# Expert rows through memory, and one stream of expert slabs, in a two-layer decoder trunk

## What was changed

An expert's input rows now lie in memory. After routing, GpSimd scatters each normed row, with the gain already in it, to two rows of a scratch tensor (cleared in layer 0). SyncE fetches the next expert's 128 rows (XT) at slab 18, TensorE turns them by 8 transposes behind slab 24, ScalarE casts the high part and VectorE takes the rest at slabs 26 and 29, into a second pair of buffers. Expert 0 is still gathered by one-hot products. The output rows of experts 0 to 6 are stored to a second scratch tensor; GpSimd fetches each token's two rows in expert 7, and VectorE weights and adds them there. Expert 7's rows still go through the one-hot products, and VectorE adds both parts at the end. The order of slabs is a, b, d of the unit before, across expert boundaries, with no break; the hardware loop has two experts a turn, and experts 0 and 7 stand outside. Weights are packed on the host as slabs, 8 KB in a row per partition, one DMA each (experts: two DMAs before). Matmuls with zeros into unused banks stand at each mixer's start, between the norm transposes of the two token blocks, and in routing.

```diff
+XT_LOAD, XT_TURN, XG_CAST = 18, 24, (26, 29)
...
+                    for e in range(NE):
+                        sp.dma_start(xg_dram[e * T:e * T + SLOTS, :].rearrange("s (k n) -> s k n", n=P),
+                                     zeros.unsqueeze(1).to_broadcast([P, D // P, P])).then_inc(xg_zero, 16)
...
+            def moe_load(i, at, n):
+                slot = (BASE_MOE + n - 1) % NSLOT
+                sp.wait_ge(slabs_used, i * MOE_SLABS + (BASE_MOE + n - NSLOT))
+                sp.dma_start(RING[:, slot, :].unsqueeze(1), moe_v[:, bass.ds(at, 1), :]).then_inc(slab_in[slot], 16)
+            def load_expert(i, e, alone, ahead):
+                for m in range(MOE_SLABS):
+                    if alone and m == 2:
+                        continue
+                    moe_load(i, e * MOE_SLABS + m, m + (alone and m < 2))
+                    if ahead and m == XT_LOAD:
+                        if alone:
+                            sp.wait_ge(scattered, 16 * 2 * TB)
+                        else:
+                            sp.wait_ge(ga_ps, i * 2 + 2)
+                        sp.dma_start(XT[:, :].unsqueeze(1), xg_v[0:SLOTS, bass.ds(e + 1, 1), :]).then_inc(xt_in, 16)
+            def load_last(i, e):
+                moe_load(i, e * MOE_SLABS + (MOE_SLABS + 2), MOE_SLABS)
+            load_expert(0, 0, True, True)
+            with sp.Fori(1, NE - 1) as e:
+                load_expert(e, e, False, True)
+            load_expert(NE - 1, NE - 1, False, False)
+            load_last(NE - 1, NE - 1)
...
-            def norm_transpose(i):
+            def zero_bank(n):
+                return nc.tensor.matmul(bank[n][:, :], zeros, CST[:, 0:512], start=True, stop=True)
+            def norm_transpose(i, between=None):
                 for b in range(TB):
+                    if b and between:
+                        between()
...
+                norm_transpose(1, lambda: [zero_bank(5 + n % 2) for n in range(5)])
...
-                gt_waits(0)
-                ye_waits(0)
-                for c in range(4):
-                    t = nc.tensor.matmul(bank[4 + c][:, :], GT[:, 0:P], YE[:, 0:512], start=True, stop=False,
-                                         skip_group_check=True)
-                    if c < 2:
-                        t.then_inc(mm_used, 1)
+                for n in range(3):
+                    zero_bank(5 + n % 2)
...
+            def turn(i):
+                pe.wait_ge(xt_in, i * 16)
+                pe.wait_ge(xg_done, i * 2)
+                for h in range(2):
+                    for k in range(4):
+                        at = (4 * h + k) * P
+                        t = nc.tensor.transpose(bank[4 + h][:, k * SLOTS:(k + 1) * SLOTS], XT[:, at:at + P],
+                                                ident[0:SLOTS, 0:SLOTS])
+                    t.then_inc(ga_ps, 1)
...
+            def item(i, par, alone, ahead):
+                for m in range(MOE_SLABS):
+                    kind, u = moe_slab(m)
+                    n = place(alone, m)
+                    if alone and m == 2:
+                        continue
                     if m < 2:
                         pe.wait_ge(xg_done, i * 2 + (m + 1))
-                        if ahead:
-                            gather(i + 1, 0)
+                    pe.wait_ge(slabs_used, i * MOE_SLABS + (BASE_MOE + n))
                     if kind == "d":
                         pe.wait_ge(at_done, i * UNITS + (u + 1))
+                        if u == 0 and not alone:
+                            pe.wait_ge(ye_done, i)
+                        down(n, u % UNITS)
                     else:
-                        if kind == "a" and u >= 2:
+                        if kind == "a" and (u >= 2 or not alone):
                             pe.wait_ge(at_done, i * UNITS + (u - 1))
-                gt_waits(i + 1)
-                if ahead:
-                    gather(i + 1, 1)
-                ye_waits(i + 1)
-                for b in range(TB):
-                    for c in range(2):
-                        t = nc.tensor.matmul(bank[4 + 2 * b + c][:, :], GT[:, b * P:(b + 1) * P],
-                                             YE[:, c * 512:(c + 1) * 512], start=False, stop=False, skip_group_check=True)
-                    t.then_inc(acc_ps, 1)
+                        gate_up(par, n, kind, u)
+                        if kind == "a" and (u >= 1 or not alone):
+                            transposes(i, u - 1)
+                    if ahead and m == XT_TURN:
+                        turn(i + 1)
...
+            def last(i, g, first):
+                transposes(i, UNITS - 1, g)
+                pe.wait_ge(slabs_used, i * MOE_SLABS + (BASE_MOE + MOE_SLABS))
+                pe.wait_ge(at_done, i * UNITS + UNITS)
+                down(MOE_SLABS, UNITS - 1)
+                pe.wait_ge(gt_done, g + 1)
+                pe.wait_ge(ye_done, i + 1)
+                for b in range(TB):
+                    for c in range(2):
+                        t = nc.tensor.matmul(bank[4 + 2 * b + c][:, :], GT[:, b * P:(b + 1) * P],
+                                             YE[:, c * 512:(c + 1) * 512], start=first, stop=False, skip_group_check=True)
+                    t.then_inc(acc_ps, 1)
...
+                item(0, 0, True, True)
+                with pe.Fori(0, NE // 2 - 1) as h:
+                    item(h * 2 + 1, 1, False, True)
+                    item(h * 2 + 2, 0, False, True)
+                item(NE - 1, 1, False, False)
+                last(NE - 1, 0, True)
...
+            def gathered(i, par, h, bk):
+                act.wait_ge(ga_ps, i * 2 + (h + 1))
+                nc.scalar.copy(XGH[par][:, 4 * h:4 * h + 4, :], bank[bk][:, 0:4 * SLOTS].rearrange("p (k s) -> p k s", k=4))\
+                    .then_inc(xgh_done, 1)
+            def rows_out(i):
                 act.wait_ge(mm_used, i * MOE_SLABS + (MOE_SLABS + 2))
                 for c in range(2):
                     t = nc.scalar.copy(YE[:, c * 512:(c + 1) * 512], bank[2 + c][0:SLOTS, :])
                 t.then_inc(ye_done, 1)
+            def item(i, par, first, alone, ahead):
+                for m in range(MOE_SLABS):
+                    if alone and m == 2:
+                        continue
+                    n = place(alone, m)
+                    if n > first:
+                        act.wait_ge(mm_used, i * MOE_SLABS + (n - NSPLIT))
+                        high_part(i, n)
+                    if m % 3 == 1 and (m > 1 or not alone):
+                        silu(i, m // 3 - 1, alone)
+                    if m == 5 and not alone:
+                        rows_out(i - 1)
+                        act.wait_ge(ye_done, i)
+                        act.dma_start(y_v[:, bass.ds(i - 1, 1), :], YE[:, :].unsqueeze(1)).then_inc(y_out, 16)
+                    if m == 20 and not alone:
+                        act.wait_ge(y_out, i * 16)
+                    if ahead and m in XG_CAST:
+                        gathered(i + 1, 1 - par, XG_CAST.index(m), 4 + XG_CAST.index(m))
+            def last(i):
+                act.wait_ge(mm_used, i * MOE_SLABS + (MOE_SLABS - NSPLIT))
+                high_part(i, MOE_SLABS)
+                silu(i, UNITS - 1)
+                act.wait_ge(mm_used, i * MOE_SLABS + MOE_SLABS)
+                for c in range(2):
+                    t = nc.scalar.copy(YE[:, c * 512:(c + 1) * 512], bank[2 + c][0:SLOTS, :])
+                t.then_inc(ye_done, 1)
...
-                    square_out(3, (4, 5, 6, 7), b, (acc_ps, TB * (NE - 1) + b + 1))
+                    act.wait_ge(rstd_done, norm_count(False, 3, b))
+                    for h in range(2):
+                        act.wait_ge(f_done, 2 * b + h + 1)
+                        t = nc.scalar.activation(XN[:, b, h * 512:(h + 1) * 512], YG[b][0][:, h * 512:(h + 1) * 512],
+                                                 ACT.Square, accum_out=STAT[:, 2 * b + h:2 * b + h + 1])
+                    t.then_inc(sq_done, 1)
...
-            nc.gpsimd.memset(GT[:, :], 0.0).then_inc(gt_done, 1)
-            pool.wait_ge(gt_done, 1)
-            nc.gpsimd.memset(YE[:, :], 0.0).then_inc(ye_done, 1)
+            pool.wait_ge(xg_zero, 16 * NE)
+            pool.wait_ge(idx_done, 1)
+            for b in range(TB):
+                for c in range(2):
+                    nc.gpsimd.indirect_dma_start(xg_dram[:, :], bass.IndirectOffsetOnAxis(IDX[:, c, b:b + 1], 0),
+                                                 XN[:, b, :], None).then_inc(scattered, 16)
+            pool.wait_ge(idx_done, 2)
+            pool.wait_ge(y_out, 16 * (NE - 1))
+            for b in range(TB):
+                for c in range(2):
+                    nc.gpsimd.indirect_dma_start(YG[b][c], None, y_dram[:, :],
+                                                 bass.IndirectOffsetOnAxis(IDY[:, c, b:b + 1], 0)).then_inc(yg_in, 16)
...
+                    STT(XN[:, b, :], X[:, b, :], RSTD[:, b:b + 1], GF, ALU.mult, ALU.mult).then_inc(xn_done, 1)
...
```

(222 more changed lines are left out.)

193 lines of the change are left out of this document (99 added, 94 removed).

## The computation

```python
def swiglu(h, wg, wu, wd):
    return (jax.nn.silu(h @ wg) * (h @ wu)) @ wd

def moe_swiglu(h, router, wg, wu, wd):        # t: 256 x 1024, wg[e]: 1024 x 3584
    logits = t @ router
    top_v, top_i = lax.top_k(logits, TOP_K)
    gates = jax.nn.softmax(top_v, axis=-1)
    comb = jnp.einsum('nk,nke->ne', gates, jax.nn.one_hot(top_i, N_EXPERTS))
    for e in range(N_EXPERTS):
        out = out + comb[:, e:e + 1] * swiglu(t, wg[e], wu[e], wd[e])

# in each layer
    h = rmsnorm(x, norm_ffn_pre[i])
    x = x + rmsnorm(f, norm_ffn_post[i])      # f: swiglu or moe_swiglu of h
```

## Baseline

| | before |
|---|---|
| median of 3 runs | 1537.65 us (1537.05 to 1538.46) |
| profiled execution, its own time | 1536.09 us |
| its span | 1534.3 us |
| TensorE matmul busy | 1476.3 us (96%) |
| VectorE busy | 1226.0 us (80%) |
| ScalarE busy | 857.8 us (56%) |
| chain that ended last, on TensorE | 90% |
| of it gate/up products (L780), down products (L769) | 40%, 20% |
| HBM read | 418.54 MB, 273 GB/s over the span |
| WL subtraction, 128 x 2048, VectorE (L1537) | 336 times, 2288 ns each |
| WH cast, 128 x 2048, ScalarE (L1043) | 336 times, 1908 ns each |

### Its profile

The page is one execution under the profiler, slowest core; times in us unless marked ns, Lnnn a source line. Parts: engine busy times, 40 slices in busy tenths (PEclk is TensorE's granted clock), DMA queues, the critical chain, the costliest instruction groups (busy, mean ns, idle before and its releaser), DMA issues.

```text
span 1534.3 us, 20425 instructions
## 1 busy us (share of the span) xinstructions
PE 1476.3 (96%) x7090; PEld 1191.0 (78%) x7090; DVE 1226.0 (80%) x1302; ACT 857.8 (56%) x755; POOL 70.4 (5%) x89
## 2 busy tenths in 40 slices
PE   7998999997998899999999999999999999999996
PEld 5663999986674688888878888888888887888885
DVE  6953575643863699899899989989989998998996
ACT  4152434322151477577767757757666775776774
POOL 1501000002410000000000000000000000000000
PEclk9999899998999799999999999999999999999999
DMA  9323555561223499999999999999999999999992
GB/s 334 108 83 125 191 186 179 185 179 55 84 83 124 141 360 368 332 358 367 366 318 366 368 319 365 369 319 363 367 341 345 365 368 318 364 369 318 366 366 79
DMA packets 315717, 420.35 MB, mean 274 GB/s; under 512 B 12256, under 2 KB 280704, under 8 KB 315536
## 3 DMA queue, kind: packets, MB, share of 16 engines
q1 hardware_dynamic: 314896, 417.50, 80.3%
q10 hardware_dynamic: 576, 2.10, 0.4%
q0 software_dynamic: 192, 0.07, 0.0%
HBM read 418.54 MB, written 1.08 MB: 273 GB/s over the span
## 4 chain that ended last, share of the span: by engine, by line
PE 90%; DVE 5%; issue 1%; ACT 1%; POOL 1%; DMA 1%; SPq 0%; DVEq 0%; POOLq 0%; ACTq 0%
PE bank L780 40%; PE bank L769 20%; PE bank L702 8%; PE bank L682 4%; PE bank L656 4%; PE bank L452 3%; PE bank L459 2%; PE bank L737 2%; PE bank L799 2%; PE bank L791 2%; PE bank L508 1%; DMA CST<-consts 1%; PE bank L493 1%; PE bank L587 1%; PE bank L714 0%
## 5 line engine op out<-in xcount | busy, mean ns | idle before, releaser
L1537 DVE TENSOR_TENSOR WL<-RING,WH 128x2048 fp32r<-128x2048 f32 x336 | 768.0, 2288 | 62.8 <-ACT WH L1043 54.7
L1043 ACT CAST WH<-RING 128x2048 fp32r<-128x2048 f32 x336 | 640.9, 1908 | 290.9 <-PE bank L780 234.3
L780 PE MATMUL bank<-WH,XGH 128*128 128x512 f32 x896 | 362.4, 404 | 0.2 <-DVE XGL L1518 0.2
L780 PE MATMUL bank<-WH,XGL 128*128 128x512 f32 x896 | 350.5, 391 | 0.0
L780 PE MATMUL bank<-WL,XGH 128*128 128x512 f32 x896 | 348.8, 389 | 0.0
L780 PEld LDWEIGHTS bank<-WH,XGL 128*128 128x128 f32 x896 | 168.1, 188 | 37.2
L780 PEld LDWEIGHTS bank<-WL,XGH 128*128 128x128 f32 x896 | 168.7, 188 | 33.6 <-issue 1.7
L780 PEld LDWEIGHTS bank<-WH,XGH 128*128 128x128 f32 x896 | 168.2, 188 | 33.2 <-issue 2.1
L769 PE MATMUL bank<-WH,ATH 128*128 128x512 f32 x448 | 139.1, 391 | 1.4 <-DVE ATL L1532 1.4
L769 PE MATMUL bank<-WL,ATH 128*128 128x512 f32 x448 | 138.2, 390 | 0.0
L769 PE MATMUL bank<-WH,ATL 128*128 128x512 f32 x448 | 138.1, 389 | 0.0
(11 more groups left out here) (223 smaller groups left out, 1484.4 us busy)
## 6 DMA issues: line engine op xcount, KB each, us to landing
RING<-moe_gate SPq DMA_DIRECT2D x224, 512.0 KB, 5.5
RING<-moe_up SPq DMA_DIRECT2D x224, 512.0 KB, 6.7
RING<-moe_down SPq DMA_DIRECT2D x224, 512.0 KB, 5.7
RING<-w_in SPq DMA_DIRECT2D x16, 1024.0 KB, 7.3
RING<-ffn_gate SPq DMA_DIRECT2D x11, 1024.0 KB, 5.2
RING<-ffn_up SPq DMA_DIRECT2D x11, 1024.0 KB, 5.2
RING<-ffn_down SPq DMA_DIRECT2D x11, 1024.0 KB, 4.8
RING<-w_out SPq DMA_DIRECT2D x8, 1024.0 KB, 4.8
```

What stands on the lines that cost most here:

```text
L780: t = nc.tensor.matmul(bank[u % 2][0:SLOTS, :], x_[:, kt, :], w_[:, k, :], start=kt == 0 and n == 0, stop=kt == KT - 1 and n == 2)
L1043: nc.scalar.copy(WH[:, m % NSPLIT, :], RING[:, (BASE_MOE + m) % NSLOT, :]).then_inc(wh_done, 1)
L1537: TT(WL[:, m % NSPLIT, :], RING[:, (BASE_MOE + m) % NSLOT, :], WH[:, m % NSPLIT, :].bitcast(F32), ALU.subtract).then_inc(slabs_used, 1)
```

## A guess before measuring

TensorE was taken to bound the expert stage; 1537.65 us less 41 us at boundaries, 3 us from zero products and 1 us from the first gather, plus 2 us at the end, gave 1494.7, say 1495 us, range 1486 to 1509 us.

## Measured

Change in run time: -2.3%.

| | before | after |
|---|---|---|
| median, same chip | 1537.35 us | 1502.67 us (1501.26 to 1503.11, 4 runs) |
| ratio | 1 | 0.9772, 95% interval 0.9755 to 0.9789 |
| profiled execution and its span | 1536.09 us, 1534.3 us | 1502.31 us, 1500.5 us |
| DMA packets | 315717 | 70495 |

The account below looks back on a forecast made before the run.

Parts of the forecast that it names:

- The main cause: Expert stage, bounded by TensorE: 7.2 us of one-hot products leave each of 7 boundaries, 0.9 us of transposes come in; 41 us gained.
- Stalls inside the stream: Inside the experts' slab stream: two more short VectorE subtractions, 0.5 us an expert allowed for stalls; about 119.5 us an expert.
- Start and end: Outside the expert stream: zero products gain 3 us, simpler first gather about 1 us, final addition and longer norm cost about 2 us.
- the simpler first gather: Gather of expert 0's rows: made simpler, it saves about 1 us.
- the longer end: VectorE's final addition ahead of the last norm, taken together with the longer norm of the rows: costs about 2 us.
- The clock part: Outside the experts: zero products fill waits where the clock is at 0.58; 3 us gained over three boundaries.
- What should lie in shadow: Scatter, row fetches and clearing were claimed to lie in shadow; no time was charged for them.
- The strongest other side: Expert weight stream: needs 369 GB/s; were 348 a limit, 126.6 us an expert, kernel about 1548 us; thought less likely; slower 0.06.

## Looking back

### Why the prediction was right in its cause and left out the longer loop

**The main cause: right.** It said that TensorE bounds the expert stage and that the 7.2 us of one-hot products at each of 7 boundaries are won almost one for one. An expert fell from 125.3 to 118.7 us wherever nothing else got in the way; these 6.6 us are net of the 0.9 us of new transposes. With those products and VectorE's work for them left out of the kernel before, its weights packed, and slab order and loop kept, the time fell from 1537.79 to 1498.05 us, though every expert then read the same rows and only the last one's output was put back. The products that stood on TensorE's path are what the measured 34.7 us come from: seven boundaries at 6.6 us are 46.2 us, of which two jumps of the loop took 10.8 us and expert 7 took 2.2 us. That leaves 33.2 us, and 32.5 us were measured in the expert stage.

**Stalls inside the stream: the term that failed.** It allowed 0.5 us an expert for VectorE and put an expert at about 119.5 us. These even stalls didn't come: an expert took 118.7 us, which is 0.8 us less, 5.6 us over seven boundaries. In their place stood two jumps back of a loop whose body had grown from one expert to two, 5.2 and 5.6 us each, which it hadn't priced. Written out as straight code the kernel took 1492.36 us: 10.3 us of the forecast gain, more than the whole miss of 7.7 us, went there. That the forecast came as near as 7.7 us is partly luck: the stalls that didn't come made up for half of the jumps. The jump as such is not the cost: a loop of one expert a turn, with its boundary products left out, jumped back six times on TensorE with no gap (1498.05 us), and the same work with two experts a turn took 1516.75 us. The instruction queues moved 0.67 MB there with one expert a turn and 1.27 MB with two. In the changed kernel they moved 1.29 MB, and with its loops written out, where every instruction is brought once, 1.14 MB. So the short body was not fetched again each turn, and the long one was. The Trainium skill, Runtime: NRT & Kernel Launch, section Instruction fetch mechanics, states that an engine holds 512 instructions, TensorE 2048, refilled in blocks of 256, and that a taken branch whose target isn't in the current window of two blocks waits for a fetch. For TensorE the traces agree with the 2048 and not with a window of two blocks: an expert is 504 matmuls, 504 weight loads and 36 transposes with their 36 loads, 1080 in all without waits (1064 in the kernel without the boundary products, which has 28 transposes), so one expert is longer than two blocks and jumped back with no gap, and two experts don't fit in 2048. Which engine's pause costs how much stays open: with TensorE's loop alone written out the runs spread from 1496.0 to 1505.9 us. In the fastest of them a jump cost 1.9 and 2.3 us in place of 5.2 and 5.6, so there more than half was TensorE's own.

**Expert 7.** VectorE's weighting of the fetched rows (two instructions, of 0.67 and 1.28 us, behind slab 24 and again behind slab 33) stood in the chain twice. From 1414.52 to 1475.66 us seven units took 61.1 us where 7 x 8.41 = 58.9 us is the pace, so about 2.2 us. The forecast had no term for it.

**Start and end.** It gave 3 us to the matmuls with zeros, which should keep TensorE's clock up outside the experts, and 1 us to the simpler first gather, and took back 2 us for the longer end. Measured were 2.0 us gained ahead of expert 0 and 0.6 us lost behind the last down product, 1.4 us net against 2. The clock part was in the right place: from 147 to 160 us the granted clock went from 0.58 to 0.85. Its size is not settled, as no run leaves the zero products out alone and the start moves from kernel to kernel. In the four traces with this start the first product of expert 0 began at 519.2 to 521.5 us, in the four without it at 522.8 to 526.3 us.

**What should lie in shadow did.** The scatter, the clearing, the row fetches and the stores were to cost nothing, and they show in no chain of the expert stage.

**The strongest other side: the danger was real, and the packing held it off.** It said that memory had given 348 GB/s late in an expert, that the unbroken stream wants 369, and that packed slabs should make the difference. With the packing undone the kernel took 1523.58 us, 20.9 us more, the traffic standing at 368 GB/s and the casts waiting 123.5 us in all for slabs. So the limit of unpacked reads was 368 GB/s and not 348, and an expert, which moves 45.1 MB with its rows, took 122.5 us. With packed slabs the stream ran at 379 GB/s with no wait for a slab, and from 545 to 580 us at 416 GB/s, so 368 GB/s is not the most that memory can give: it is the limit of reads cut into short rows and two DMAs a slab, and the runs don't say which of the two. The packing alone, on the kernel before, gave nothing (ratio 0.9994, 0.9985 to 1.0004): it paid only once the boundary no longer let the ring refill.

### What to carry to other kernels

Price a break between two blocks by what the bounding engine does in it, and then ask what the break was hiding: here it hid a stream of reads close to its limit (363 GB/s inside an expert, 368 GB/s where the reads set the pace), and taking it away without repacking the weights would have given back 20.9 us. If a loop's body is made longer, count its instructions on each engine: two jumps back in a doubled body cost 10.3 us, and those in the short one nothing. Packing alone gave nothing, the rest of the change without packed expert weights 15 us (1538.69 to 1523.58 us), both together 35 us.

### What the runs showed of the hardware

A jump back in a long body cost more than the pause itself. After the pause in the changed kernel the next 12 matmuls took 4.61 us in place of 2.75, and in the two-expert loop without boundary products 5.49 us; there the granted clock was 0.62 from 896 to 905 us, a mix of its two levels of 1.2 and 2.4 GHz, after TensorE had been idle for 5.2 us. The pauses also come one behind another: in the chain of the changed kernel ScalarE's 4.78 us stand ahead of the cast and the subtraction, and 2.21 us of TensorE behind them. And with the change to packed slabs alone, where rows of 1 KB and 4 KB became rows of 8 KB and two DMAs a slab one, the busy share of the DMA engines from 652 to 762 us fell from 1.07 to 0.95, at 363 and 364 GB/s.
